# Two projection groups moved ahead of the recurrent gates, and a first step in order of arrival

**Profiler page.** The page is one execution under the profiler, slowest core; times in us unless marked ns, Lnnn a source line. Parts: engine busy times, 40 slices in busy tenths (PEclk is TensorE's granted clock), DMA queues, the critical chain, the costliest instruction groups (busy, mean ns, idle before and its releaser), DMA issues.

```text
span 2686.9 us, 45152 instructions; the slowest of 8 cores (2685.1 to 2686.9 us)
## 1 busy us (share of the span) xinstructions
PE 2643.2 (98%) x14119; PEld 1393.5 (52%) x14272; DVE 1803.9 (67%) x2364; ACT 1397.5 (52%) x2028; POOL 482.4 (18%) x885
## 2 busy tenths in 40 slices
PE   7999999999999999999999999999999999999998
PEld 3444555565444455556544445555654444555564
DVE  4883489833888359883488726887358863689736
ACT  4771367722766246762367624766236651566423
POOL 2221122111111122111121112121112111222110
PEclk9999999999999999999999999999999999999999
DMA  8966656654667766675467685657456677545543
GB/s 116 152 86 87 90 95 109 109 98 69 108 117 127 122 87 101 109 124 86 68 99 125 127 125 80 111 97 138 65 73 118 105 140 117 91 87 99 101 71 110
DMA packets 178228, 278.13 MB, mean 104 GB/s; under 512 B 67152, under 2 KB 72272, under 8 KB 177488
## 3 DMA queue, kind: packets, MB, share of 16 engines
q0 software_dynamic: 102544, 182.76, 49.2%
q1 hardware_dynamic: 75456, 92.47, 13.4%
HBM read 407.19 MB, written 37.32 MB: 165 GB/s over the span
## 4 chain that ended last, share of the span: by engine, by line
PE 98%; DMA 1%; issue 1%; DVE 0%; ACT 0%; POOL 0%; DVEq 0%; ACTq 0%; POOLq 0%
PE ps L292 87%; PE ps L326 8%; PE ps L305 2%; DMA xb<-xT 1%; PE ps L307 0%; DVE XV L582 0%; ACT junk L445 0%; DVE XV L608 0%; DVE XV L797 0%; ACT T L478 0%; DVE XV L595 0%; POOL xb L831 0%; DVE XV L810 0%; POOL wring L824 0%; DVEq L966 0%
## 5 line engine op out<-in xcount | busy, mean ns | idle before, releaser
L292 PE MATMUL ps<-xb,wring 128*128 128x384 bf16 (+1 forms) x10150 | 1914.4, 347 | 24.1 <-DMA xb<-xT 19.4
L292 PEld LDWEIGHTS ps<-xb,wring 128*128 128x128 bf16 x10240 | 1002.5, 98 | 906.4 <-issue 24.4
L824 POOL DMA_DIRECT2D wring<-wall x640 | 352.1, 552 | 1654.8 <-PE ps L292 1616.5
L742 DVE SCALAR_TENSOR_TENSOR XC<-XC,ps 128x384 f32<-128x384 f32 (+1 forms) x160 | 97.2, 608 | 433.4 <-PE ps L292 426.2
L514 ACT ACTIVATE XC<-ps,der 128x384 f32<-128x384 f32 (+1 forms) x160 | 98.8, 625 | 524.1 <-PE ps L292 263.1
L471 ACT ACTIVATE SGC<-ps,parT 128x384 f32<-128x384 f32 (+1 forms) x160 | 99.7, 624 | 352.2 <-PE ps L292 352.2
L622 DVE SCALAR_TENSOR_TENSOR XC<-XR,parT,XC 128x1024 f32<-128x1024 bf16 (+1 forms) x192 | 263.4, 1372 | 5.1 <-issue 0.3
L292 PE MATMUL ps<-pb,wring 128*128 128x384 bf16 (+1 forms) x1271 | 259.0, 347 | 0.5
L292 PE MATMUL ps<-qb,wring 128*128 128x384 bf16 (+1 forms) x1272 | 259.0, 347 | 0.4
L326 PE MATMUL ps<-wo,mb 128*128 128x512 bf16 x1027 | 233.3, 379 | 6.3 <-issue 2.2
L751 DVE SCALAR_TENSOR_TENSOR V<-V,ps 128x384 f32<-128x384 f32 (+1 forms) x160 | 97.2, 608 | 133.6 <-PE ps L292 133.6
(11 more groups left out here) (79 smaller groups left out, 2280.7 us busy)
## 6 DMA issues: line engine op xcount, KB each, us to landing
wring<-wall POOLq DMA_DIRECT2D x640, 256.0 KB, 5.3
xscr<-XV SPq DMA_DIRECT2D x51, 512.0 KB, 5.6
XV<-xscr SPq DMA_DIRECT2D x51, 512.0 KB, 6.2
XV<-xin SPq DMA_DIRECT2D x17, 512.0 KB, 6.9
wo<-wo_d POOLq DMA_DIRECT2D x32, 256.0 KB, 7.0
y<-XV SPq DMA_DIRECT2D x16, 512.0 KB, 3.8
GB<-gb_d SPq DMA_DIRECT2D x4, 1024.0 KB, 13.1
xb<-xT POOLq DMA_DIRECT2D x3, 768.0 KB, 10.4
```

What stands on the lines that cost most here:

```text
L292: ins = e.matmul(ps[:, bk, 0:N], wring[:, s, k * 128:(k + 1) * 128], src[:, k, o + col:o + col + N], start=(k == 0), stop=(k == NCH - 1))
L742: e.scalar_tensor_tensor(out=XC[:, col:col + N], in0=XC[:, col:col + N], scalar=1.0, in1=ps[:, BANK["yr", f, j, t][0], 0:N], op0=ALU.add, ...
L824: e.dma_start(out=wring[:, n % NSLOT, :], in_=wall[n // NU // 2, n % NU]).then_inc(S["d_w%d" % (n % NSLOT)], 16)
```

**Old kernel.**

| | before |
|---|---|
| median of 3 runs | 2688.85 us |
| profiled execution, its own time | 2688.48 us |
| its span on the slowest core | 2686.9 us |
| spans of the 8 cores | 2685.1 to 2686.9 us |
| TensorE (PE) busy | 2643.2 us, 98% |
| VectorE (DVE) busy | 1803.9 us, 67% |
| ScalarE (ACT) busy | 1397.5 us, 52% |
| GpSimd (POOL) busy | 482.4 us, 18% |

**Task.**

```python
z = x @ w_in + b_in
xr, gr, cb, cc, ch, gc, g_rnn, g_conv = jnp.split(z, SPLITS, axis=-1)
xr_c, c4_new = _causal_dwconv(c4_buf, xr, conv4_w)
xr_c = xr_c + conv4_b
hs, hT = _rglru(xr_c, h0, reset, w_rg_a, b_rg_a, w_rg_x, b_rg_x, rg_lambda)
y_rnn = (hs * jax.nn.silu(gr)) @ w_rnn_out
v, c3_new = _causal_dwconv(c3_buf, cc * ch, conv3_w)
y_conv = (cb * v * jax.nn.silu(gc)) @ w_conv_out
m = jax.nn.sigmoid(g_rnn) * y_rnn + jax.nn.sigmoid(g_conv) * y_conv
out = m @ w_out
x = _layernorm(ALPHA * x + out, ln_g, ln_b)
```

**Patch.** In all eight halves (`AHEAD` holds every `f`) TensorE projects `cb` and the next channel's `xr` directly behind `gc`, ahead of the gates. VectorE evicts `cb` behind the `ch` tiles, ScalarE the next `xr` behind `gc`, ahead of the gates' evictions. The order of the weight ring is the same. In the first channel step of the first half, 44 matmuls on a zeroed tile run while the first loads are under way; the token tile 1 is loaded in two halves of 256 columns, with the second and third weights ahead of it; and TensorE projects each piece of `xr`, `cc`, `ch` and `gc` in the order in which tokens and weights are sent for.

```diff
+NWARM = 44
+AHEAD = tuple(range(NF))
...
+            def branch_and_next(f, c):
+
+                for t in range(NT[f % 2]):
+                    proj("cb", f, c, t, xb)
+                if c < NCH - 1:
+                    for t in range(NT[f % 2]):
+                        proj("xr", f, c + 1, t, xb)
+
+            def part(kind, z):
+
+                s = weights(kind, 0, 0)
+                bk = bank(kind, 0, 0, 1)
+                for k in range(NCH):
+                    ins = e.matmul(ps[:, bk, z * 256:z * 256 + 256], wring[:, s, k * 128:(k + 1) * 128],
+                                   xb[:, k, 512 + z * 256:768 + z * 256], start=(k == 0), stop=(k == NCH - 1))
+                if z:
+                    ins.then_inc(S["p_" + kind], 1)
+
+            def first_step():
+
+                e.wait_ge(S["v_const"], 2)
+                for _ in range(NWARM):
+                    e.matmul(ps[:, 7, :], junk[:, 0:128], junk[:, 0:512], start=True, stop=True)
+                e.wait_ge(S["d_x0"], 16)
+                for kind in ("xr", "cc", "ch"):
+                    proj(kind, 0, 0, 0, xb)
+                e.wait_ge(S["d_x1"], 16)
+                for kind in ("xr", "cc", "ch"):
+                    part(kind, 0)
+                proj("gc", 0, 0, 0, xb)
+                part("gc", 0)
+                e.wait_ge(S["d_x1b"], 16)
+                for kind in ("xr", "cc", "ch", "gc"):
+                    part(kind, 1)
...
+                    if f in AHEAD:
+                        branch_and_next(f, c)
                     if c == 0:
                         e.wait_ge(S["d_wab"], 16 * (l + 1))
                     e.wait_ge(S["v_xcb"], row(f, c))
...
                     if projected(f, c):
                         out_block(f - 1, c)
-                    for t in range(n):
-                        proj("cb", f, c, t, xb)
-                    if c < NCH - 1:
-                        for t in range(n):
-                            proj("xr", f, c + 1, t, xb)
+                    if f not in AHEAD:
+                        branch_and_next(f, c)
...
+                    if f in AHEAD and c < NCH - 1:
+                        take_xr(f, c + 1)
                     if f or c:
                         e.wait_ge(S["v_p"], row(f, c) - 1)
...
-                    if c < NCH - 1:
+                    if f not in AHEAD and c < NCH - 1:
                         take_xr(f, c + 1)
...
             e.memset(epst[:], 4.0 * EPS).then_inc(S["v_const"], 1)
+            e.memset(junk[:], 0.0).then_inc(S["v_const"], 1)
...
                         for t in range(1, NT[h]):
                             u_tile(f, c, t)
+                        if f in AHEAD:
+                            branch(f, c)
                     if chain:
...
             load(0)
             load_x(0)
-            load_x(1)
-            for n in range(1, 4):
-                load(n)
+            load(1)
+            load(2)
+            e.dma_start(out=xb[:, :, 512:768], in_=xT[:, :, 512:768]).then_inc(S["d_x1"], 16)
+            load(3)
+            e.dma_start(out=xb[:, :, 768:1024], in_=xT[:, :, 768:1024]).then_inc(S["d_x1b"], 16)
+            load(4)
+            load(5)
             e.dma_start(out=wab[:], in_=wab_d[0]).then_inc(S["d_wab"], 16)
-            for n in range(4, NSLOT):
+            for n in range(6, NSLOT):
                 load(n)
```

More of the change, by code:

```diff
@@ L118, in pe_groups @@
         n = NT[f % 2]
-        out += [("xr", f, 0, t) for t in range(n)]
+        if f:
+            out += [("xr", f, 0, t) for t in range(n)]
         for c in range(NCH):
-            out += [("cc", f, c, t) for t in range(n)]
-            out += [(k, f, c, t) for k in ("ch", "gc") for t in range(n)]
+            if f or c:
+                out += [("cc", f, c, t) for t in range(n)]
+                out += [(k, f, c, t) for k in ("ch", "gc") for t in range(n)]
+            else:
+                out += [(k, 0, 0, t) for t in range(n) for k in ("xr", "cc", "ch")]
+                out += [("gc", 0, 0, t) for t in range(n)]
+            if f in AHEAD:
+                out += [("cb", f, c, t) for t in range(n)]
+                if c < NCH - 1:
+                    out += [("xr", f, c + 1, t) for t in range(n)]
             out += [(k, f, c, t) for t in range(n) for k in ("ga", "gx")]
@@ L125, in pe_groups @@
                 out.append(("o", f - 1, c, 0))
-            out += [("cb", f, c, t) for t in range(n)]
-            if c < NCH - 1:
+            if f not in AHEAD:
+                out += [("cb", f, c, t) for t in range(n)]
+            if f not in AHEAD and c < NCH - 1:
                 out += [("xr", f, c + 1, t) for t in range(n)]
@@ L188 @@
     "g_zero", "g_xh", "g_uh", "g_xr", "g_u",
-    "d_par", "d_tail", "d_wab", "d_tr0", "d_tr1", "d_wo", "d_st", "d_so", "d_gb",
+    "d_par", "d_x1b", "d_tail", "d_wab", "d_tr0", "d_tr1", "d_wo", "d_st", "d_so", "d_gb",
 ] + ["d_w%d" % i for i in range(NSLOT)] + ["d_x%d" % i for i in range(5)] + [
@@ L336, in pe_prog @@
                         e.wait_ge(S["d_tr%d" % z], 16 * ((blk(f - 2, NB[h] - 1) + 1 - z) // 2))
-                for t in range(n):
-                    if l == 0:
-                        e.wait_ge(S["d_x%d" % (2 * h + t)], 16)
-                    proj("xr", f, 0, t, xb)
-                for c in range(NCH):
-                    for t in range(n):
[L343 to L347, removed]
+                if f == 0:
+                    first_step()
+                else:
+                    for t in range(n):
+                        if l == 0:
+                            e.wait_ge(S["d_x%d" % (2 + t)], 16)
+                        proj("xr", f, 0, t, xb)
+                for c in range(NCH):
+                    if f or c:
+                        for t in range(n):
+                            proj("cc", f, c, t, xb)
+                        for t in range(n):
+                            proj("ch", f, c, t, xb)
+                        for t in range(n):
+                            proj("gc", f, c, t, xb)
+                    if f in AHEAD:
+                        branch_and_next(f, c)
                     if c == 0:
@@ L574, in u_tile, with branch @@
                                        in1=CC[:, col:col + np_], op0=ALU.add, op1=ALU.mult).then_inc(S["v_u"], 1)
+            def branch(f, c):
+                l, h = divmod(f, 2)
+                for t, (col, np_, ns) in enumerate(TL[h]):
+                    N = np_ + ns
+                    e.wait_ge(S["p_cb"], seq(f, c, t))
+                    e.wait_ge(S["a_gc"], seq(f, c, t))
+                    e.scalar_tensor_tensor(out=SGC[:, col:col + N], in0=ps[:, BANK["cb", f, c, t][0], 0:N],
+                                           scalar=par(l, 2, c), in1=SGC[:, col:col + N], op0=ALU.add,
+                                           op1=ALU.mult).then_inc(S["v_cb"], 1)
             def residual(f, b):
```

**Outcome.** Slower: a run takes 0.86% more time than it did.

| | before | after |
|---|---|---|
| median | 2688.85 us | 2712.81 us |
| ratio, 95% interval | | 1.0086, 1.0072 to 1.0100 |
| span of the slowest core | 2686.9 us | 2711.2 us |
| spans of the 8 cores | 2685.1 to 2686.9 us | 2708.2 to 2711.2 us |

The kernel became 24 us slower.

The account below looks back on a forecast made before the run. The prediction took TensorE, busy for 98% of the span, to bound the kernel. From 2688.85 us it took 4.3 us off at the start and zero in the steady steps: 2684.5 us, range 2680 to 2689.

Parts of the forecast that it names:

- The step that failed: In the steady channel steps: the order changes, not the work, so the sum is zero as long as no wait appears.
- the lead of the gates over the convolution: In the steady steps: gates get two groups more of lead over the convolution; no time of its own.
- VectorE's 67%: VectorE, 67% busy on average, should evict the branch while TensorE projects the next rows; no time of its own.
- The strongest way to the other side: VectorE and ScalarE release gate banks late; TensorE waits 0.3 us in each of 64 steps, +19 us, about 2704 us.
- the 2%: The chance of 0.02 given to the whole kernel becoming slower by over 2%.
- The start: Before the first gates at about 37.1 us: dummies and groups filling the wait gain 4.6 us, of which 4.3 were taken.

**Why the prediction was wrong.**

The prediction was 2684.5 us with a range of 2680 to 2689; measured were 2712.81 us.

**The main cause.** The output block takes two PSUM banks at once, and in the four odd halves TensorE waits there for the second one, which the new order empties too late: 0.28 us in seven steps of each half, about 2.04 us in the eighth, and on the slowest cores 1.7 us more in the eighth at the lower clock. With the block filled bank by bank, so that its first half covers the wait for the second bank, and nothing else changed, the kernel took 2693.1 us: 19.7 of the 24 us came back. With the order of before in the odd halves, and the new one in the even halves, it took 2690.2 us.

**The step that failed** is "the order changes, not the work, so the sum there is zero as long as no wait appears". The work was the same, but the wait appeared, and the kernel before could have shown how near it was. The prediction looked at the lead of the gates over the convolution, which did grow, and at VectorE's 67%. It never asked which group holds the banks that the output block takes. The Trainium skill says on the page "PSUM — Partial Sum Buffer", section "The four PSUM rules", that one matmul's output fits into one bank of at most 512 columns; the trace agrees, as the block is written by 16 matmuls of 512 columns each, eight for either bank. Before, these were the banks of the last two `gc` tiles, each emptied by one ScalarE instruction of 0.58 us, and the last was done 0.25 us ahead of the block, the same distance as after, where the block does wait. The margin was nothing: on core 7, the kernel before already has one listed wait of 0.2 us at an output block, for an eviction of `gc`. After, they are the banks of the next rows' last two tiles, and the last of these is emptied in three pieces that take 0.93 us from first start to end. The gates cover only about 1 us of TensorE's time. An average of 67% says nothing about such a margin.

**The last channel step** is where one step's wait became seven times as long. It has no next rows to project, so the branch stands right ahead of the gates. VectorE evicts the branch (until 522.9 us), then forms the product of the channel before (until 524.2 us), whose input ScalarE's first tanh overwrites; the tanh runs from 524.34 us, and its bank is the block's second. The Trainium skill says on the page "TensorE: Matmul & The Clock Gate", section "Architectural detail: the array is 16× 32×32, not 1× 128×128", that VectorE's and ScalarE's queues are strict FIFO; the runs agree. With the product put ahead of the branch's eviction, and nothing else, the wait fell from 2.04 to 0.58 us (0.93 us in the last half), the granted clock stayed at 1.00 behind it (half 1, core 7), and the kernel took 2698.5 us.

**The strongest way to the other side**, as the prediction had it, was that VectorE and ScalarE release gate banks late because their evictions come in another order, at 0.3 us in each of all 64 steps: 19 us, about 2704 us. The kind was right, evictions in another order release a bank late, and the sum came near, in part by luck: the wait is in half of the steps, in 28 of the 32 for a bank of the next rows and not of a gate, with 0.28 to 0.42 us listed, and in four, for a gate's bank, the cost is 3.7 us where the clock falls. The 2704 us lay outside the stated range and had no chance of their own; the 2% stood for a loss over 2%, which they are not.

**The start** was right in kind and too small: 4.3 us were forecast, 5.8 came between the slowest cores. The dummies took 446 ns a matmul down to 222, and the last piece of tokens let TensorE go on at 27.65 us, not 29. What the prediction missed is that this gain needs the moved groups. With the new first step alone, and no group moved in any half, the gates stand at once behind the last landing, TensorE waits 4.85 us for the convolved rows, and the six cores whose granted clock stayed at 1.00 after 48 us ended at 2686.8 to 2689.5 us, no earlier than before. The branch and the next rows fill that hole: with them ahead, the first gates follow without a listed wait. So the two parts of the change belong together in the first half. The order of before in all later halves, with the new one in the first alone, was not run.

**The end of the first half** was not in the prediction's sum at all. With the branch gone from behind the last gates, TensorE comes to the product of the last channel 3.5 us of work sooner and waits 2.76 us; another 0.61 us go to the gates ahead of it. The first gates of half 1 come at 327.60 us (core 7); without the six groups of 1.30 us that now precede them in that half it would be 327.60 - 7.8 = 319.8 us, against 321.88 us on the slowest core before, so only 2.1 of the 5.8 us are left there and 3.7 are given back.

**The sum, as measured:** -5.8 (start) + 3.7 (end of the first half) + 3 x 0.5 (even halves behind it) + 4 x 6.4 (odd halves) = 25.0 us; the spans differ by 24.3 us. The 6.4 us are 6.85 us for an odd and an even half less 0.48 for the even one. The rows of core 7 agree: its 28 short waits are 0.30 us on average (8.5 us in all), each wait costs 0.06 us more than is listed, as shown above, and 7 x 0.36 + 2.1 + 1.7 = 6.3 us. For the 0.7 us by which the sum exceeds the spans no row names a cause. None of the kernels that were run is faster than the one before (2688.8 us); the block filled bank by bank together with the product put first was not run.

**What to carry to other kernels.**

In a ring of PSUM banks, moving a group changes who empties which bank for every group behind it. Before reordering, list for each group the one that held its bank and what empties it, and look first at the group that takes two banks and at the first and last steps, where neighbours are missing. Where an output takes two banks, waiting for each only when it is filled hides most of such a margin: it gave back 19.7 us here.

An earlier start is worth only as much as the next dependent stage lets through; look for the work that can fill the hole before counting the gain.

**What the runs showed of the hardware.**

The same wait had two prices. In the kernel after, at the output block of the last step of the odd halves, all eight cores waited 2.04 us (32 places, listed as 2.3 us where the record of the first matmul is missing); in 22 of them the 16 matmuls behind it took 5.0 to 5.3 us, with the granted clock partly at the 1.2 GHz level, in 10 they took 3.4 to 3.6 us. The cores that fell in all four places (0, 4 and 7) are the ones with the longest spans, 2710.8, 2711.2 and 2711.2 us. At the end of the first half all eight cores waited 2.68 to 2.77 us, and again the 16 matmuls behind the wait took 5.3 us on four of them (2, 3, 5 and 6) and 3.6 us on the others.

With the new first step alone all eight cores waited 4.84 to 4.86 us for the first gates, and the granted clock behind it, from 36 to 41 us, was 0.50 to 0.79. From 48 us on six of them were at 1.00. Cores 2 and 3 were back at 1.00 too, from 41 to 45 us; then, with TensorE busy and no further wait, the granted clock fell to 0.81 and was 0.81 in every stretch looked at from 46 to 206 us, before it rose to 1.00 again. A step of core 3 took 26.25 us there instead of 21.58. So this was not the lower clock behind the wait lasting longer, but a second fall. Cores ended near 2717 us at a mean granted clock of 0.986 in 7 of the ten executions of this kernel; of the kernel before, one of 31 had two such cores (2724 us, 0.984). What brings this fall, and whether the wait has a part in it, isn't settled by these runs.
